# Block 0's key search in a fused three-layer kernel: one pair of heads beside the query projection, three pairs beside the row dots

### Which function is being tuned?

```python
def peer(h, wq, k1, k2, u, v):
    ...
    q = (t @ wq).reshape(T, PEER_HEADS, 2, PEER_KEY_DIM // 2)
    s1 = jnp.einsum('thd,hnd->thn', q[:, :, 0], k1).astype(jnp.float32)
    s2 = jnp.einsum('thd,hnd->thn', q[:, :, 1], k2).astype(jnp.float32)
    v1, i1 = lax.top_k(s1, PEER_TOPK)
    v2, i2 = lax.top_k(s2, PEER_TOPK)
    cand = (v1[..., :, None] + v2[..., None, :]).reshape(T, PEER_HEADS, PEER_TOPK * PEER_TOPK)
    cand_idx = (i1[..., :, None] * PEER_N_KEYS + i2[..., None, :]).reshape(T, PEER_HEADS, PEER_TOPK * PEER_TOPK)
    sc, pos = lax.top_k(cand, PEER_TOPK)
    idx = jnp.take_along_axis(cand_idx, pos, axis=-1)
    g = jax.nn.softmax(sc, axis=-1).astype(t.dtype)

    def block(args):
        tb, ib, gb = args
        act = jax.nn.gelu(jnp.einsum('thkd,td->thk', u[ib], tb), approximate=False)
        return jnp.einsum('thk,thkd->td', gb * act, v[ib])
    ...
```

### Which lines change?

Block 0's search has only its first pair beside the projection, one part at every second sub-step. The other 24 parts stand beside dots 4 to 27, one per dot. None is left between the projection and the first dot. Block 1's search moves from every third dot from 12 on to every second from 29 on. The softmax of block 0's gates is taken per pair, after dots 4, 16, 26 and 36, where it was taken once after dot 8, and the first coefficients come after dot 5 (8 before). The first four U gathers wait for their own quarter of `RAW` in the last tile, where the first one waited for all of `WL`.

```diff
-TOP_AT, TOP_EVERY = 12, 3
+TOP_AT, TOP_EVERY = 29, 2
+TOP_INSIDE = TOP_STEPS
...
-                    if n == 0:
-
-                        pool.wait_ge(s["wl_done"], 8 * N_TILES)
+                    if n < 4:
+
+                        pool.wait_ge(s["wl_done"], 8 * (N_TILES - 1) + 2 * (n + 1))
...
-            def gate_exp(m):
-                act.wait_ge(s["tk_e"], 4 * (m + 1))
-                act.activation(GATE[:, m * PICKS:(m + 1) * PICKS], GATE[:, m * PICKS:(m + 1) * PICKS], ACT.Exp)\
-                    .then_inc(s["tk_g"], 1)
+            def gate_exp(m, i, pairs):
+
+                act.wait_ge(s["tk_e"], 4 * m + i + pairs)
+                cols = GATE[:, m * PICKS + 32 * i:m * PICKS + 32 * (i + pairs)]
+                act.activation(cols, cols, ACT.Exp).then_inc(s["tk_g"], pairs)
...
-            gate_exp(0)
+            gate_exp(0, 0, 1)
             for q in range(N_PICKS // BATCH):
+                if q in (3, 5, 7):
+
+                    gate_exp(0, (q - 1) // 2, 1)
                 if q == 26:
-                    gate_exp(1)
+                    gate_exp(1, 0, 4)
...
-                step = step_at(place, TOP_FIRST, 1, TOP_STEPS * 4)
+                step = step_at(place, TOP_FIRST, 2, TOP_INSIDE)
                 if step is not None:
                     if step == 0:
                         dve.wait_ge(s["tk_iota"], 1)
-                    top_part(0, step // TOP_STEPS, step % TOP_STEPS)
+                    top_part(0, 0, step)
...
-            inside = 8 * (Q_TILE + 4) - TOP_FIRST
-            for step in range(inside, 3 * TOP_STEPS):
-                top_part(0, step // TOP_STEPS, step % TOP_STEPS)
...
-                if n < TOP_STEPS:
-                    top_part(0, 3, n)
-                if n == TOP_STEPS:
-                    gates(0)
+                step = step_at(n, BATCH, 1, 3 * TOP_STEPS)
+                if step is not None:
+                    top_part(0, 1 + step // TOP_STEPS, step % TOP_STEPS)
+                if n == 4:
+                    gates(0, 0, 1)
+                i = step_at(n, 16, 10, 3)
+                if i is not None:
+                    gates(0, 1 + i, 1)
...
                 if n == GATES_AT:
-                    gates(1)
-                if n == TOP_STEPS:
-                    coefficients(0)
-                if n > TOP_STEPS and n % BATCH == 1:
+                    gates(1, 0, 4)
+                if n > BATCH and n % BATCH == 1:
                     coefficients(n // BATCH - 1)
```

More of the change, by code:

```diff
@@ L1631, in _, with gates @@
             phase("peer_q")
[L1632 to L1638, removed]
+            def gates(m, i, pairs):
+                dve.wait_ge(s["tk_g"], 4 * m + i + pairs)
+                g3 = GATE[:, m * PICKS + 32 * i:m * PICKS + 32 * (i + pairs)].rearrange("p (h k) -> p h k", k=16)
+                gs = gsum[:, 0:2 * pairs]
+                link(dve.tensor_reduce(gs, g3, AX.X, ALU.add))
+                link(dve.reciprocal(gs, gs))
+                link(dve.tensor_tensor(g3, g3, gs.unsqueeze(2).broadcast_to([P, 2 * pairs, 16]), ALU.mult))
             def coefficients(q):
```

### What did one profiled run look like?

How to read it: one execution, slowest core, us unless ns; L and a number is a source line. 1 busy time by engine, 2 the same in 40 slices (tenths; PEclk the granted TensorE clock), 3 DMA queues, 4 the chain that set the end, 5 groups by cost and what they waited for, 6 DMA issues and landing times.

```text
span 2965.5 us, 31159 instructions
## 1 busy us (share of the span) xinstructions
PE 2497.8 (84%) x12386; PEld 1786.3 (60%) x12386; DVE 1626.1 (55%) x2261; ACT 949.8 (32%) x1555; POOL 694.8 (23%) x751
## 2 busy tenths in 40 slices
PE   7999888999999999999899387777777677777776
PEld 6997877899898799789689332222222232222222
DVE  4757494544445544346556976656555444444444
ACT  4557455533775443343554110000010001000001
POOL 6003150000000000440000243333334343333331
PEclk9999999999999999899899699999999999999999
DMA  6644304555444535244255699999999999999997
GB/s 195 206 143 142 114 1 154 173 185 182 151 151 143 184 122 193 73 133 152 71 185 171 246 404 422 421 422 421 421 422 422 421 421 422 422 421 422 421 422 318
DMA packets 200416, 779.53 MB, mean 263 GB/s; under 512 B 16564, under 2 KB 20880, under 8 KB 134096
## 3 DMA queue, kind: packets, MB, share of 16 engines
q0 software_dynamic: 74400, 537.15, 43.8%
q1 hardware_dynamic: 125872, 240.40, 24.4%
HBM read 775.40 MB, written 2.10 MB: 262 GB/s over the span
## 4 chain that ended last, share of the span: by engine, by line
DMA 34%; PE 27%; DVE 5%; issue 1%; ACT 1%; POOL 0%; DVEq 0%; ACTq 0%; POOLq 0%
DMA VROW<-in_peer_v_dram,WORK 33%; PE bank L1720 26%; DMA UROW<-in_peer_u_dram,WORK 1%; DVE WL L1089 1%; DVE BIG L1680 1%; DVE WORK L1385 0%; DVE BIG L1386 0%; DVE WORK L1388 0%; DVE WORK L1387 0%; PE bank L1774 0%; DVE WORK L1384 0%; PE bank L1817 0%; DVE BIG L1395 0%; DVE WORK L1397 0%; DVE BIG L1393 0%
## 5 line engine op out<-in xcount | busy, mean ns | idle before, releaser
L1720 PE MATMUL bank<-VROW,WORK 128*128 128x512 f32 x2024 | 926.8, 603 | 368.2 <-DMA VROW<-in_peer_v_dram,WORK 301.2
L1720 PEld LDWEIGHTS bank<-VROW,WORK 128*128 128x128 f32 x2024 | 367.3, 190 | 927.0 <-issue 745.7
L1680 DVE CUSTOM_DVE_ANT_0 BIG<-UROW,bank 128x2048 f32<-128x2048 f32 x256 | 585.5, 2288 | 562.7 <-DMA UROW<-in_peer_u_dram,WORK 548.5
L1089 DVE TENSOR_TENSOR WL<-RAW,WH 128x1024 fp32r<-128x1024 f32 (+2 forms) x464 | 544.4, 1182 | 544.2 <-ACT WH L594 542.9
L594 ACT ACTIVATE WH<-RAW 128x1024 fp32r<-128x1024 f32 (+2 forms) x464 | 465.9, 1020 | 480.6 <-PE bank L1720 480.1
L1720 PE MATMUL bank<-HH,WH 128*128 128x256 f32 x2112 | 604.0, 286 | 8.0 <-issue 4.8
L1720 PE MATMUL bank<-HL,WH 128*128 128x256 f32 x2112 | 598.7, 283 | 0.0
L1720 PE MATMUL bank<-HH,WL 128*128 128x256 f32 x2112 | 598.5, 283 | 0.0
L1720 PEld LDWEIGHTS bank<-HH,WH 128*128 128x128 f32 x2112 | 406.2, 192 | 14.3 <-issue 12.2
L1720 PEld LDWEIGHTS bank<-HL,WH 128*128 128x128 f32 x2112 | 406.4, 192 | 0.0
L1720 PEld LDWEIGHTS bank<-HH,WL 128*128 128x128 f32 x2112 | 406.2, 192 | 0.0
(11 more groups left out here) (322 smaller groups left out, 1739.8 us busy)
## 6 DMA issues: line engine op xcount, KB each, us to landing
RAW<-in_w_in_odd_dram SPq DMA_DIRECT2D x64, 1024.0 KB, 5.0
RAW<-in_w_in_even_dram SPq DMA_DIRECT2D x48, 1024.0 KB, 5.0
RAW<-in_w_in_dram SPq DMA_DIRECT2D x44, 1024.0 KB, 4.9
RAW<-in_w_out_even_dram SPq DMA_DIRECT2D x16, 1024.0 KB, 5.0
RAW<-in_w_out_odd_dram SPq DMA_DIRECT2D x16, 1024.0 KB, 5.0
RAW<-in_w_out_dram SPq DMA_DIRECT2D x16, 1024.0 KB, 5.1
RAW<-in_peer_wq_dram SPq DMA_DIRECT2D x16, 1024.0 KB, 5.1
UROW<-in_peer_u_dram,WORK POOLq DMA_INDIRECT x256, 27.0
```

What stands on the lines that cost most here:

```text
L1089: dve.tensor_tensor(WL[:, sl:sl + 2, 0:w], raw[:, k0:k0 + 2, 0:w], WH[:, sl:sl + 2, 0:w].bitcast(F32), ALU.subtract).then_inc(s["wl_done"], 1)
L1680: dve.tensor_tensor_reduce(out=JUNK[:, n % 2, :], in0=UROW[:, b, :], in1=TT, op0=ALU.mult, op1=ALU.add, scale=1.0, scalar=0.0, accum_out=D ...
L1720: return pe.matmul(dst, lhsT, rhs, start=start, stop=stop, skip_group_check=True)
```

### How fast was the old version?

| | |
|---|---|
| time, median of 3 runs | 2963.93 us (2962.32 to 2968.41) |
| profiled execution, its own time / span | 2967.45 / 2965.5 us |
| PE / VectorE / ScalarE / GpSimd busy | 84% / 55% / 32% / 23% |
| queue of the row gathers (q0) | 537.15 MB |
| GB/s in the slices from 1705 us on, but the last | 404, then 421 to 424 |
| first U gather is issued at | 1651.95 us, after a wait for VectorE's `WL` |
| the chain that ended last | DMA of V rows 33%, TensorE 26% of the span |

### What was predicted before the run?

The prediction took the kernel past the projection as bound by the DMA at 422 GB/s; 10.7 + 3 + 1 = 14.7 us of its 15.4 us idle time would go, giving 2949.5 us, range 2944 to 2957 us.

### Did it help?

New time over old: 0.9955, so close to no change.

| | before | after |
|---|---|---|
| time, median of 5 runs each | 2967.59 us (2962.32 to 2968.49) | 2952.97 us (2950.74 to 2954.62) |
| ratio of the two, 95% interval | | 0.9955 (0.9943 to 0.9966) |
| span of the profiled execution | 2965.5 us | 2952.7 us |
| PE / VectorE / ScalarE / GpSimd busy | 84 / 55 / 32 / 23% | 85 / 55 / 32 / 24% |
| start of the last key scores | 1655.53 us | 1656.08 us |

The change made the kernel about 13.4 us faster by the ratio, 14.6 us by the medians, 12.8 us by the spans. The time lies in the forecast range. The kernel before had a median 3.7 us above the one that the forecast started from, so the forecast difference (14.4 us) fits better than the forecast time (2949.5 us).

A forecast was written before the change was run, and what follows sets the result against it.

The forecast's parts named there:

- The passage from a stage bound by TensorE to one bound by the DMA: Handover from projection to gathered rows: the change is worth what it takes out of the DMA's idle time, 15.4 us.
- in steady flow only bytes count: Gather flow after the passage: only transferred bytes matter, 537.15 MB at 422 GB/s, 4.97 us a pick.
- three stretches: DMA idle time at the passage, against 422 GB/s: losses of 5.0, 7.2 and 3.2 us, 15.4 us in all.
- Without the seven parts the first dots start 10.7 us earlier: Between projection and dots: operand formed 10.7 us earlier, seventh gather moves from 1673.26 to about 1662.5 us.
- The rows are there in time: Last projection tile: the first four U gathers leave during it, so their rows are there for the earlier dots.
- Bare first dots close holes of 3 us: First four dots: they follow at about 2.4 us instead of 4.05, closing holes of about 3 us between next gathers.
- The last hole: V gathers waiting for TensorE: coefficients at dot 5 instead of 8 take a third of 3.2 us, counted as 1 us.
- The second and third terms: First dots and V gather wait: 3 us from faster first dots, 1 us from earlier coefficients.
- The projection doesn't end sooner: Projection: it should not end sooner, as TensorE is already full there.
- A dot with its part stays under 4.97 us: Dots 4 to 27 with 24 parts: 4.59 us each, under the 4.97 us that the DMA wants.
- a first term: Start of the dots: 10.7 us from forming their operand without the seven search parts ahead.
- a last one: Last DMA hole, V gathers waiting for TensorE: 1 us of 3.2 from earlier coefficients.

### Why was the prediction right, and where steps of it were not?

**The main cause of the 13.4 us is that the stream of gathered rows, which the DMA moves, starts sooner and runs dry less where it takes over from the projection. The largest part shown by a run is the delay of the first dot, 7.4 us.** Before, VectorE came to the operand of the dots 10.75 us after the last key scores had ended, because seven parts of block 0's search stood ahead of it. After, it waits for the scores and starts at once. With 24 parts put ahead of the first dot again, as before the change, and all else of the change kept, the kernel took 2962.25 us, ratio 0.9980 to the kernel before where the changed kernel has 0.9955: 7.4 us.

**A second part is how many rows are queued ahead of the DMA when the V gathers have to wait for TensorE.** With the search beside the very first dots and the first coefficients behind dot 8, both as before, the kernel took 2958.22 us, ratio 0.9975: 5.9 us. With the late coefficients alone it took 2953.32 us and with the parts at the first dots alone 2955.92 us, against 2952.97 us, and neither ratio differs from the changed kernel's. The two losses of 7.4 and 5.9 us make 13.3 of the 13.4 us, but by the intervals of the ratios each is known to some 4 us only. So this sum is no proof that nothing else counts.

**The rows also had to come sooner.** Before, the sixth row landed at 1673.54 us, when the seventh gather had already left (1673.26 us); after, it landed at 1664.92 us. Between 1630 and 1650 us the DMA moves 173 GB/s where there were 2, which is 8.1 us' worth of rows at 422 GB/s. Between 1650 and 1730 us it loses 7.3 us against that rate, where it lost 15.4: another 8.1 us. The account is rough, as it comes to some 3 us more than the spans differ by. The rows start sooner by two parts of the change: the first four gathers wait each for its own quarter of the buffer, and VectorE, with less search beside the projection, splits the last weights sooner. With the first of them undone the kernel took 2953.33 us and with the second undone 2952.74 us, so neither is missed alone. Undone together they were not run. With the first undone, the first gather still left 9.56 us ahead of the last key scores (3.58 us before the change), and the DMA ran full at 424 GB/s from 1650 to 1670 us; so both together should be worth up to some 6 us, an estimate.

Below, "by the profile" means the time from the start of the last key scores to the end of the profiled execution.

Point by point:

- *The passage from a stage bound by TensorE to one bound by the DMA is where the change is paid, and in steady flow only bytes count.* Right in kind: past 1800 us both kernels keep the same pace, mostly 4.97 us a pick. But the passage was counted from too late. The forecast took 14.7 us out of the 15.4 us that the DMA lost in three stretches from 1650 us on, and only 8.1 of these went. What it left out of its sum is the stretch ahead of them, where the DMA had moved 2 GB/s and now moves 173. The Trainium skill (DMA: Bandwidth & Descriptors, "Where 436 GB/s comes from") puts the ceiling of the paths into the on-chip memory at 435 GB/s; the trace has 421 to 422 in this flow, close under it. The same section has transfers from HBM bound at about 358 GB/s, and the rate measured here is above that.
- *Without the seven parts the first dots start 10.7 us earlier.* Right as a move: from the last key scores to the seventh gather it was 17.73 us and is 7.07 us, 10.66 us less. At the end of the kernel it was worth less: putting the delay back alone costs 7.1 us by the profile and 7.4 us by the ratio (9.3 us by the medians). That run also has 16 parts fewer beside the dots than the changed kernel, which may have given some of it back; a run with 9 fewer ended 1.7 us sooner after the key scores by the profile, but no sooner by its time (2952.74 us). Part of what is missing shows in the landings. With the delay put back, 13.1 us pass between the landing of the sixth row and that of the seventh, against 4.3 us in the changed kernel: the DMA loses 8.8 us there and not 10.7, because its sixth row is still on the way when the changed kernel issues the seventh gather. The other 1 to 2 us are not settled. In the kernel before, whose rows came late too, these landings were only 5.1 us apart: without the earlier rows the earlier dots could not have brought 10.7 us.
- *The rows are there in time as the first four gathers leave during the last tile.* They are there, but the early gathers are not needed for it. With the early gathers taken back the first one left 9.56 us ahead of the key scores instead of 18.01, and the kernel took 2953.33 us, the same. The lighter projection alone brings it forward by 6.0 us from the 3.58 us of the kernel before.
- *Bare first dots close holes of 3 us.* Too large as a term of its own. With the parts back beside them the time from the key scores to the end rose by 0.9 us. What the bare dots do is to free buffers sooner, so that GpSimd issues ahead: the seventh to ninth gathers follow each other at 2.21 us, quicker than the DMA's 2.49.
- *The last hole shrinks by a third, 1 us of 3.2, as the coefficients come earlier.* This step failed in size and in reason. The hole closed altogether (420 GB/s from 1710 to 1730, where there were 355), and the early coefficients are not needed for it: with coefficients as late as before, GpSimd was held for 8.53 us and the DMA stayed at 421 GB/s, because the queue was long: the last gather issued ahead of the hold landed 17.3 us after its issue. It opens only when the coefficients are late and the queue is short as well; then that gather landed after 8.1 us, and the same kind of hold, 7.43 us, took 4.0 us out of the DMA. The second and third terms were no sum but two covers of one hole: with bare first dots and early coefficients forecast 4 us together, measured 5.1 us when both were undone, by the profile.
- *The projection doesn't end sooner.* Right for TensorE: the last key scores start at 1656.08 us (1655.53 before). VectorE's share of it does end sooner, the last weight split at 1645.65 us instead of 1651.06, and gathers wait for that split. With 17 parts beside the projection again, and none ahead of the dots, the kernel took 2952.74 us.
- *A dot with its part stays under 4.97 us, so 24 of them beside the dots cost nothing.* Right on average: dots 13 to 20 took 4.70 us each, coefficients included (1709.60 to 1747.21 us for eight), and the DMA stayed at 420 to 424 GB/s.

The forecast of 14.7 us met a gain of 13.4 us by the ratio because a first term that was too large and a last one that was too small made up for each other. That the sum came so close is in part luck.

### What carries over to other kernels?

Where a stage bound by one engine hands over to a stream bound by the DMA, look for what keeps the first consumer from freeing its first buffer: that cost more here than anything else that a run undid. The first transfers must be early enough as well, and the idle time to win back begins where the first of them could leave. Then look at how many transfers are queued at each later wait: a wait costs only what the queue doesn't cover, so two remedies for one hole don't add up, and undoing one at a time can show nothing for either; undo both. Work can stay beside a stage that another engine fills; only what stands between its end and the first consumer has to go.

### What did the runs show of the hardware that was not expected?

A single gather takes much longer from issue to landing than its share of the flow. In the kernel after, between 1655 and 1800 us, the quickest U row landed 5.4 us after its issue, while in the flow the DMA passes a row every 2.49 us. With the coefficients late and the parts beside the first dots, the gather issued after the hold found an empty queue and landed 5.5 us after its issue, so each time the queue runs dry costs this start as well. The Trainium skill (DMA: Bandwidth & Descriptors, "Anatomy of one DMA — SWDGE (gpsimd) path") has a fixed part of about 2 us in a transfer issued by GpSimd; the 5.4 us, against 2.49 us of moving, agree with a fixed part and put it, issue included, at up to 2.9 us, an estimate.

TensorE enters the V products slowly. The groups of V products between 1680 and 1720 us in the kernel after (columns: count, then duration in ns, least / median / most):

```profile
L1725 PE MATMUL bank<-VROW,WORK x63: 592/593/1223, 1685.2 to 1719.9; 128*128 128x512 f32 x63
```

After 27 us without work the first product takes 1223 ns and the next one 1061, about twice the 592 ns of the later ones, with the granted clock at 0.50 from 1670 to 1680 (1.2 GHz) and at 1.00 from 1690 to 1700 (2.4 GHz). By this reading the first V buffers come free later, and the queue has to cover that too; what it costs no run here shows.
